# Three orders of work in a mixture-of-experts kernel: a fixed loop offset on TensorE, an out-of-line branch, and a re-ordered wide expert pass

### What is the reference?

```python
def first_block(x, ...):                       # attention + recurrent mixer, then the mixture of experts
    ...
    x = x + mixed @ w_out[l]
    x = x + moe_ffn(rms_norm(x, norm2_g[l]), ...)
    return rms_norm(x, final_g)

def moe_ffn(xn, w_router, b_router, w_gate, b_gate, w_up, b_up, w_down, b_down):
    logits = (xf @ w_router + b_router).astype(jnp.float32)   # 256 tokens, 32 experts
    top_v, top_i = lax.top_k(logits, TOP_K)                    # TOP_K = 4
    gates = jax.nn.softmax(top_v, axis=-1)
    ...                                                       # tokens sorted by expert
    def expert_block(args):
        xb, e = args
        g = xb @ w_gate[e] + b_gate[e]                         # 1024 -> 1024
        u = xb @ w_up[e] + b_up[e]
        g = jnp.minimum(g, SWIGLU_LIMIT)
        u = jnp.clip(u, -SWIGLU_LIMIT, SWIGLU_LIMIT)
        glu = g * jax.nn.sigmoid(SWIGLU_ALPHA * g)
        return ((u + 1.0) * glu) @ w_down[e] + b_down[e]
    ...                                                       # weighted by the gates, summed per token

def reference(...):
    x = first_block(...)
    return second_block(x, ...)   # sparse attention, pooling, cross attention, FFN; convolution, cross attention, FFN
```

### What was edited?

It does four things. (1) TensorE's two expert loops get a fixed place in the program: the loop's first instruction is put at slot 100 of a 256-slot block, and a branch leads over the padding. (2) For expert 24 the branch is written so that the narrow pass falls through, and the wide pass stands at the end of the program. (3) In the wide pass, half of the scatter is moved behind the turn of the tokens, the pick of the next tokens is moved between the last up products, and four down products go ahead of the second turn of the up half. (4) ScalarE's order follows: the sigmoid's table is touched after the copies of the pass's start, the picked tokens are copied between the two up copies, and a new semaphore (`y_half`) lets the wide scatter start on the first half of the output.

```diff
@@ -31,6 +31,7 @@
 FF2 = 2816
 NG = FF2 // 256
 TAPS = 31
+LOOP_SLOT = 100
 IDX = 64
 INDEX_BANKS = (0, 1, 6, 7)
 ROUNDS = 64 // 8
@@ -337,7 +338,7 @@
             lnstd_ready lnz_ready lnsig_ready yc_ready out_stored""".split()
         S = {n: sem(n) for n in names}
         moe_sem_names = """sel_ready selg_ready selT_mm selT_ready xa_mm xgt_ready xs_mm xs_ready y_mm y_ready
-            y_zero wscat_mm chain chain2
+            y_zero y_half wscat_mm chain chain2
             g_mm g_ready u_mm u_ready tg_mm tu_mm sig_in sig_ready h_ready""".split()
 
         M = {n: sem(f"moe_{n}") for n in moe_sem_names}
@@ -928,8 +929,8 @@
                 pe.wait_ge(M["y_ready"], n + 1)
                 pe.wait_ge(M["selT_ready"], n + 1)
                 scatter_halves(n, 0)
+                turn_tokens(n, 1)
                 scatter_halves(n, 1)
-                turn_tokens(n, 1)
                 pe.wait_ge(M["xs_ready"], nth(n, 1))
                 mm = None
                 def gate_up(j, kk, w):
@@ -959,29 +960,42 @@
                             mm = gate_up(j, kk, w)
                             if frees and kk == 0 and j == 6 + w:
                                 mm.then_inc(S["units_done"], 1)
-                turn_wide(n, 0, 1)
-                pick_tokens(n + 1, 0)
+                        if w == 1 and j == 6:
+                            turn_wide(n, 0, 1)
+                            pick_tokens(n + 1, 0)
+
+                def down(j, kk, h):
+                    f = 2 * (j - 8) + kk
+                    mm = pe.matmul(PS[6 + h][:, :], hT[f // 4][:, f % 4, :], weights(e, j, kk, h),
+                                   start=(f == 0), stop=(f == C - 1))
+                    if frees and kk == h == 0:
+                        mm.then_inc(S["units_done"], 1)
+                    return mm
+
+                await_expert_unit(e, 8)
+                pe.wait_ge(M["h_ready"], nth(n, 0))
+                down(8, 0, 0)
+                down(8, 1, 0)
                 turn_wide(n, 1, 1)
-                pe.wait_ge(M["h_ready"], nth(n, 0))
-                for j in range(8, 12):
+                down(8, 0, 1)
+                down(8, 1, 1)
+                for j in range(9, 12):
                     await_expert_unit(e, j)
                     if j == 10:
                         pe.wait_ge(M["h_ready"], nth(n, 1))
                         select_T(n, False, PS[4])
                     for kk in range(2):
-                        f = 2 * (j - 8) + kk
                         for h in range(2):
-                            mm = pe.matmul(PS[6 + h][:, :], hT[f // 4][:, f % 4, :],
-                                           weights(e, j, kk, h),
-                                           start=(f == 0), stop=(f == C - 1))
-                            if frees and kk == h == 0:
-                                mm.then_inc(S["units_done"], 1)
+                            mm = down(j, kk, h)
                 mm.then_inc(M["y_mm"], 1)
 
                 turn_tokens(n + 1, 0)
                 pe.wait_ge(M["selT_ready"], n + 2)
-                pe.wait_ge(M["y_ready"], n + 2)
                 for c in range(C):
+                    if c == 0:
+                        pe.wait_ge(M["y_half"], n + 1)
+                    if c == 4:
+                        pe.wait_ge(M["y_ready"], n + 2)
                     mm = pe.matmul(PS[c // 2][:, (c % 2) * T:(c % 2 + 1) * T], yS[:, c * P:(c + 1) * P],
                                    selgT[:, :], start=False, stop=False, skip_group_check=True)
                     if frees and c == 0:
@@ -1000,19 +1014,32 @@
                     wide_pass(e, e, True)
                 pe.nop()
 
+            def kept_expert(e):
+
+                here = pe.bass.cur_bb
+                pe.wait_ge(M["xs_ready"], nth(e, 0))
+                pe.br_cond(tokens_of(e) < NARROW + 1, "pe_kept_narrow", "pe_kept_wide")
+                pe.bass.switch_bb("pe_kept_narrow", parent=here)
+                narrow_pass(e, e)
+                pe.br("pe_kept_done")
+                pe.bass.switch_bb("pe_kept_done", parent=here)
+                return here
+
             def expert_in_blocks(e):
                 for b in range(BLOCKS):
                     pe.wait_ge(M["xs_ready"], nth(e * BLOCKS + b, 0))
                     wide_pass(e * BLOCKS + b, e, b == BLOCKS - 1)
 
-            def experts(one):
-
-                with pe.Fori(0, KEPT) as e:
+            def experts(one, kept_one):
+
+                slots = {pe.engine: LOOP_SLOT}
+                with pe.bass.Fori(0, KEPT, engines=[pe.engine], head_slot=slots) as e:
                     one(e)
                 pe.wait_ge(S["kept_loaded"], 160)
-                one(KEPT)
-                with pe.Fori(KEPT + 1, E) as e:
+                here = kept_one(KEPT)
+                with pe.bass.Fori(KEPT + 1, E, engines=[pe.engine], head_slot=slots) as e:
                     one(e)
+                return here
 
             pe.wait_ge(S["flag_ready"], 1)
             most = pe.value_load(flag[0:1, 0:1], min_val=0, max_val=T)
@@ -1020,7 +1047,7 @@
             pe.br_cond(most > WIDE, "pe_general", "pe_common")
             pe.bass.switch_bb("pe_common", parent=entry)
             first_tokens()
-            experts(expert)
+            kept_from = experts(expert, kept_expert)
             pe.wait_ge(M["y_ready"], E + 1)
             pe.wait_ge(M["selT_ready"], E + 1)
             scatter_halves(E, 0)
@@ -1310,9 +1337,13 @@
             assert AT["ffn1"] + 3 * NG == N_UNITS
             pe.br("pe_done")
 
+            pe.bass.switch_bb("pe_kept_wide", parent=kept_from)
+            wide_pass(KEPT, KEPT, True)
+            pe.br("pe_kept_done")
+
             pe.bass.switch_bb("pe_general", parent=entry)
             first_tokens()
-            experts(expert_in_blocks)
+            experts(expert_in_blocks, expert_in_blocks)
             pe.wait_ge(M["y_ready"], E * BLOCKS + 1)
             pe.wait_ge(M["selT_ready"], E * BLOCKS + 1)
             scatter_halves(E * BLOCKS, 0)
@@ -1579,26 +1610,29 @@
                 for w in range(2):
                     act.wait_ge(M["sig_in"], nth(n, w))
                     f((sg, gA[0])[w], ge[w], ACT.Sigmoid, scale=1.702).then_inc(M["sig_ready"], 1)
-                for w in range(2):
-                    act.wait_ge(M["u_mm"], nth(n, w))
-                    f(uA[w], PS[6 + w][:, :], ACT.Copy).then_inc(M["u_ready"], 1)
+                act.wait_ge(M["u_mm"], nth(n, 0))
+                f(uA[0], PS[6][:, :], ACT.Copy).then_inc(M["u_ready"], 1)
+                copy_picked(n + 1, 0)
+                act.wait_ge(M["u_mm"], nth(n, 1))
+                f(uA[1], PS[7][:, :], ACT.Copy).then_inc(M["u_ready"], 1)
 
             def act_pass(n, wide):
-                f(small[:, 24:25], V("eps6"), ACT.Sigmoid)
                 if wide:
                     copy_picked(n, 1)
                     widen_xs(n)
+                    f(small[:, 24:25], V("eps6"), ACT.Sigmoid)
                     wide_halves(n)
                 else:
+                    f(small[:, 24:25], V("eps6"), ACT.Sigmoid)
                     act.wait_ge(M["g_mm"], nth(n, 0))
-                    for name in ("xgt_ready", "xs_ready"):
+                    for name in ("xgt_ready", "xs_ready", "y_half"):
                         act.sem_inc(M[name], 1)
                     halves(n)
-                copy_picked(n + 1, 0)
+                    copy_picked(n + 1, 0)
                 if wide:
                     selected(n, PS[4])
                     act.wait_ge(M["y_mm"], n + 1)
-                    f(yS[:, 0:512], PS[6][:, :], ACT.Copy)
+                    f(yS[:, 0:512], PS[6][:, :], ACT.Copy).then_inc(M["y_half"], 1)
                     f(yS[:, 512:D], PS[7][:, :], ACT.Copy).then_inc(M["y_ready"], 1)
                     copy_xs(n + 1)
                 else:
```

### Where does the old version spend its time?

One profiled execution on the slowest core, in us unless ns is written; L12 is line 12 of the kernel. 1 busy time (PEld: TensorE's weight loads), 2 busy tenths in 40 slices (PEclk: granted clock), 3 DMA queues, 4 the chain that ended last, 5 costly groups with the idle time before them and its releaser, 6 DMA issues. The chain is left out here.

```text
span 2107.6 us, 26110 instructions
## 1 busy us (share of the span) xinstructions
PE 2054.4 (97%) x9682; PEld 1296.5 (62%) x9683; DVE 575.2 (27%) x1263; ACT 400.6 (19%) x768; POOL 6.1 (0%) x23
## 2 busy tenths in 40 slices
PE   8999999999999999999999999999999999999999
PEld 7677333333343344333333777888888877888888
DVE  4643112111122111221122476320001893220001
ACT  3432112111112111221122122310000212310000
POOL 0000000000000000000000000000000000000000
PEclk9999999999999999999999999999999999999999
DMA  8255999999989998999999732524444433334420
GB/s 324 82 197 231 419 422 421 423 422 422 422 345 411 422 385 345 422 420 397 423 422 422 301 110 101 199 100 160 148 152 160 160 120 121 119 120 159 144 77 21
DMA packets 79187, 562.33 MB, mean 267 GB/s; under 512 B 9073, under 2 KB 9457, under 8 KB 11665
## 3 DMA queue, kind: packets, MB, share of 16 engines
q1 hardware_dynamic: 78208, 554.95, 66.2%
q0 software_dynamic: 912, 6.42, 0.8%
HBM read 557.14 MB, written 4.19 MB: 266 GB/s over the span
## 5 line engine op out<-in xcount | busy, mean ns | idle before, releaser
L473 PE MATMUL bank<-xn,ring 128*128 128x256 f32 x2144 | 470.4, 380 | 0.9 <-ACT B L1329 0.6
L473 PEld LDWEIGHTS bank<-xn,ring 128*128 128x128 f32 x2144 | 407.7, 190 | 61.8 <-issue 5.5
L895 PE MATMUL bank<-ring,B 128*64 128x512 f32 x1912 | 425.5, 597 | 19.0 <-DMA ring<-in_stream 13.6
L1329 ACT ACTIVATE B<-bank 128x512 f32<-128x512 f32 (+2 forms) x290 | 151.1, 532 | 1171.2 <-PE bank L473 425.8
L895 PEld LDWEIGHTS bank<-ring,B 128*64 128x64 f32 x1912 | 132.1, 137 | 290.5 <-issue 241.3
L914 PE MATMUL bank<-ring,B 128*64 128x512 f32 x928 | 205.5, 595 | 0.0
L1235 PE MATMUL bank<-B,ring 128*128 128x256 f32 x704 | 155.2, 379 | 0.0
L1235 PEld LDWEIGHTS bank<-B,ring 128*128 128x128 f32 x704 | 133.8, 190 | 18.2
L914 PEld LDWEIGHTS bank<-ring,B 128*64 128x64 f32 x928 | 64.1, 137 | 120.8 <-issue 120.8
L2133 DVE TENSOR_TENSOR B<-bank,mbias 128x512 f32<-128x512 f32 x34 | 23.5, 691 | 389.5 <-PE bank L880 344.7
L473 PE MATMUL bank<-xg,ring 128*128 128x256 f32 x416 | 99.8, 395 | 9.0 <-DMA ring<-in_stream 9.0
(11 more groups left out here) (326 smaller groups left out, 1475.6 us busy)
## 6 DMA issues: line engine op xcount, KB each, us to landing
ring<-in_stream SPq DMA_DIRECT2D x519, 1024.0 KB, 14.6
mem_kv<-ring POOLq DMA_DIRECT2D x2, 1024.0 KB, 6.8
B<-mem_kv POOLq DMA_DIRECT2D x2, 1024.0 KB, 6.5
xT<-in_x SPq DMA_DIRECT2D x1, 1024.0 KB, 4.9
ring<-in_mem SPq DMA_DIRECT2D x1, 1024.0 KB, 17.2
mem_kv<-xg POOLq DMA_DIRECT2D x1, 1024.0 KB, 4.1
xn<-in_stream SPq DMA_DIRECT2D x2, 512.0 KB, 22.1
sq<-in_stream SPq DMA_DIRECT2D x2, 512.0 KB, 21.5
```

Source lines behind the costliest of these rows:

```text
L473: mm = pe.matmul(dst[:, m, :], tile(u, m * C + k), rhs[:, k, :], start=(k == 0), stop=(k == C - 1))
L895: mm = pe.matmul(PS[4 + kind][NARROW * h:NARROW * (h + 1), :], xs[:, k % 4, NARROW * (k // 4):NARROW * (k // 4 + 1)], weights(e, j, kk, h) ...
L1329: return act.activation(out_, in_, fn, **kw)
```

### What were the times without the change?

| what | value |
|---|---|
| time, median of 3 runs | 2111.21 us |
| the profiled execution's own time | 2109.71 us |
| its span in the trace | 2107.6 us, granted TensorE clock 0.995 on average |
| TensorE matmuls busy (PE) | 2054.4 us, 97% |
| VectorE busy (DVE) | 575.2 us, 27% |
| ScalarE busy (ACT) | 400.6 us, 19% |
| DMA | 562.33 MB, mean 267 GB/s; about 422 GB/s through much of the expert stage |
| narrow gate and up products, L895 | 425.5 us, 597 ns each |
| wide gate and up products, L938 | 55.8 us for 128 instructions, 594 ns each, between 558.3 and 779.5 us |

### Did it help?

The kernel needs nearly the same time, 0.29% less.

The changed kernel takes 2105.82 us (median of 10 runs) where the kernel before takes 2112.18 us (median of 10 runs): the ratio is 0.9971, with a 95% interval from 0.9963 to 0.9980. By the ratio the change is worth 6.1 us of 2111 us; the two medians lie 6.4 us apart. The profiled execution after took 2106.09 us and has a span of 2103.9 us; the profiled one of before, 2109.71 us, was among the fastest of its kernel, so that the two spans lie only 3.7 us apart.

The account below looks back on a forecast made before the run. TensorE was taken to set the pace through the middle and end of the expert stage. Wide passes 4.0 us plus second-loop entry 4.7 us made 8.7 us, less 1 us held back: 2103.5 us, range 2098 to 2110 us.

Parts of the forecast that it names:

- the slow clock behind it: Granted clock 0.97 after the second loop's start; its first 64 products take 15.57 us against 13.95: 1.6 us to save.
- The entry of the second loop: Between expert 24 and the second loop: 4.21 us idle read as program fetch; 3.1 us saved, 4.7 us with the clock.
- the branch over the padding: The one branch left at the second loop's entry, priced like the first loop's entry at 1.12 us.
- The wide pass: Three TensorE waits for ScalarE, 4.7 us over two passes: first two gone (3.0 us), third halved (about 1 us), 4.0 us.
- the ring of weights has a lead: Behind the first wide pass of the expert stage: TensorE time saved there should reach the end; no size of its own.
- The 1 us held back: At the first loop: 1 us subtracted from the 8.7 us sum in case its entry became longer.
- The forecast of no idle time at the jumps back: At the loops' back edges: no idle time before the change and none expected after.
- The strongest way to a slower kernel: Fetch at each branch of 29 narrow passes, 1.12 us each: 32 us, about 2139 us; slower by over 0.2%: 0.11.

### Why was the prediction right in sum and where its steps missed?

**The outcome and its cause.** The forecast was 2103.5 us, 7.7 us faster, within 2098 to 2110 us; the kernel takes 2105.82 us and is 6.1 us faster (ratio 0.9971). Two things make it so. TensorE no longer stands still between expert 24 and the second loop, which with the slow clock behind it cost 5.9 us, and each of the two wide passes is 1.3 us shorter. Of these 8.6 us 3.2 us are returned in the last experts, where TensorE then waits longer for weights. With the wide pass changed alone the kernel took 2109.50 us, and with the loops and the branch changed alone 2108.36 us, against 2111.37 us before. With part of the last experts' weights left out in both kernels, which then compute with old ones, the two medians lay 8.6 us apart, and the passes of the last experts, 3.2 us longer after than before, took the same 177.3 us in both.

**The entry of the second loop: the right cause, sized too small.** The prediction took TensorE's 4.21 us of idle time ahead of the second loop as program fetch behind the branch over the unused wide pass, left 1.12 us of it for the branch over the padding, and counted 1.6 us for the slow clock behind it, 4.7 us in all. The runs showed 5.9 us: the stretch from the end of expert 24 to the end of expert 25's gate and up products shrank from 20.42 to 14.53 us, its granted clock rose from 0.92 to 1.00, and no entry cost was left. That the jump is to blame is shown, by one profile each: with only the wide pass of expert 24 moved out of line the idle time was gone, and with only the loops at their fixed offset it was 6.54 us. That it is fetch, the DMA records make likely: before, a transfer of 16 KiB on the instruction queue began at 966.8 us, just after TensorE had stopped at 966.64 us, and the first product followed at 970.85 us. The records do not say which engine such a transfer serves. The Trainium skill, page "Runtime: NRT & Kernel Launch", section "Instruction fetch mechanics", says that a taken branch whose target lies outside the pages held near the engine stalls until the target is fetched; the trace agrees at this jump (4.21 us with it, none without it). But the jumps inside the loops, the same branch and a jump back in each narrow pass, show no idle time in the kernels before and after once the loop is entered.

**The wide pass: 4.0 us forecast, 2.67 us measured.** TensorE had three waits for ScalarE in a wide pass: before the gate products, before the second turn of the up half, and before the scatter. The prediction took the first two as gone and halved the third. The second did go (0.70 us per pass) and the third fell from 0.83 to 0.34 us, a little better than half. The first, 0.82 us, did not go: 0.50 us came back before the turn of the tokens, which the change puts ahead of half of the scatter. The timeline of ScalarE shows why, first before, in the pass that begins at 553.05 us, then after, in the one that begins at 552.48 us:

```profile
554.54 1.28 ACT L1329 ACT_TABLE_LOAD   x1 [1.00 <-issue]
...
555.94 0.58 ACT L1329 ACTIVATE B<-bank 128x512 f32<-128x512 f32 x1
```

```profile
554.04 1.28 ACT L1360 ACT_TABLE_LOAD   x1 [1.07 <-issue]
555.33 0.60 ACT L1360 ACTIVATE B<-bank 128x512 f32<-128x512 f32 x1
...
557.35 1.28 ACT L1360 ACT_TABLE_LOAD   x1
```

The change moved the sigmoid behind the copies, so that its table load should no longer hold them up. But a load of 1.28 us still stands ahead of the first copy, and the sigmoid's comes as a second one at 557.35 us: the whole trace has 64 loads after and 62 before. The copy begins 2.85 us into the pass, where it was 2.89 us before. It ends at 555.93 us, and the turn begins at 555.98 us. The Trainium skill, page "ScalarE activation tables: per-element evaluation and per-set limits", section "Table sets in the compiler and the runtime", says that the compiler places the table loads block by block; the trace agrees that a load stands at the head of the wide pass's code, whose first instruction is now a plain copy. The last 0.18 us per pass are in the products themselves: TensorE's busy time in a wide pass rose from 54.26 to 54.44 us, with the same 173 products in more and smaller groups. So 2.35 us of waits per pass became 0.84 us, and 1.51 - 0.18 = 1.33 us are left.

**The step that failed: that behind the first wide pass the ring of weights has a lead, so that the time saved reaches the end.** The prediction looked at the waits up to 1100 us and found none for weights behind the first wide pass. At 1145 us, in expert 31, the kernel before already had three, 1.6 us. A narrow pass takes TensorE 27.3 us, while passes that wait for weights last about 29.8 us, so by these rows the DMA's lead over TensorE shrinks by about 2.5 us in each narrow pass, and before the change it was used up only in the last expert. The idle 4.2 us had refilled part of it: they cost TensorE 5.9 us but the DMA less, since its rate in that stretch was 392 GB/s with them and 421 GB/s without. Without them the waits in the last experts rose from 1.6 to 3.5 us and, with the products broken into small groups by the waits, the passes of experts 25 to 31 took 3.19 us longer in all. For the wide passes the step held, because there the DMA is the one that waits: it moved 379 and 355 GB/s in them, against 422 GB/s where TensorE waits for weights. In sum 2.67 + 5.89 - 3.19 = 5.4 us by the traces, against 8.7 us by the prediction's terms. That those terms come so near to the 8.6 us gained at the two places is luck: one was 1.3 us too large and the other 1.2 us too small. And the 1 us that brought the forecast to 7.7 us was held back for another loss than the one that came.

**What was set aside rightly.** The 1 us held back for a longer entry of the first loop was not needed: 1.12 us became 1.19 us. The forecast of no idle time at the jumps back to the start of a loop held with the change as a whole. The strongest way to a slower kernel, a fetch at each branch of 29 narrow passes, did not occur in any of the kernels; the nearest to it was a single 1.51 us at the first jump back when the loops had no fixed offset.

### What carries over to other kernels?

Read waits up to the end of a stage before saying that saved time reaches its end: a bandwidth limit that shows as three short waits in the last pass can take back a third of a gain made earlier. Where a stall without a releaser stands behind a branch over code that does not run, let the common path fall through and put the rare one elsewhere. A fixed place for the loop did harm without that in the one run of it (6.54 us of idle time instead of 4.21 us, 2115.71 us in all); with it, it took away 1.51 us of idle time in the trace, but no run shows that it saved time. When an instruction is moved so that a table load comes later, look in the timeline whether the load went with it.

### What was not expected of the hardware?

The idle time behind one and the same jump is not a constant: it was 4.21 us in the kernel before, 4.03 us with the wide pass changed alone, 2.66 us in the kernel before with fewer weights, and 6.54 us with a padded loop behind it. The first three have something in common that the idle time hides: a transfer of 16 KiB on the instruction queue begins at 966.8, 963.8 and 964.9 us, and the first product follows 4.1 us after each. In the third the transfer began about 1.5 us before TensorE had finished its earlier products, and so much less of it showed. With the padded loop there were two such transfers, at 963.6 and 969.4 us, and the first product came 4.0 us after the second. After each of the four stops the first 64 products took 15.57 to 16.28 us where 13.95 us is usual, so these stops cost another 1.6 to 2.3 us at the lower clock.

The stretch just behind the experts, from the first projection to the spread of the statistics, took 13.81 us in the profile after and 12.08 us before, with a granted clock of 0.88 and 0.86. In it, after the change, TensorE waited 1.3 us for VectorE, which it did not before:

```profile
1168.57 1.13 PE L474 MATMUL bank<-xg,ring 128*128 128x256 f32 x4 [0.30 <-DVE xg L1837]
1170.74 1.13 PE L474 MATMUL bank<-xg,ring 128*128 128x256 f32 x4 [1.04 <-DVE xg L1837]
```

The same two waits stand in the profiles of the wide pass changed alone and of the fall-through alone, and not in that of the loops and the branch changed together. They come where the clock dips only after the first products of the stretch: in its first 2 us the granted clock was 1.00 in the three profiles with the waits and 0.50 before and with the loops and the branch alone, where those products are slower and the waits vanish. In the profile of the changed kernel with fewer weights, whose TensorE program is the same, the clock was 0.50 there, the waits are absent, and the stretch took 11.78 us. So the waits do not belong to the changed program as such. What decides when the clock dips, and how often it costs the changed kernel these 1.7 us, stays open.
